# Row fetches between weight loads, gelu in later heads, first masked scores behind four preparations

### Which function is being tuned?

```python
p = z @ w_in                                   # u | q | f | i | og | ga | gb, 1024 columns each
# state-space branch
y = s_re @ c_re - s_im @ c_im + d * u          # scan over the tokens, 64 groups of 16 channels
y = gelu(y)
y_a = y * sigmoid(y @ w_glu)
# gated recurrent branch: 8 heads of 128, chunks of 16 tokens
scores = where(causal, q_in @ k_in.T, 0)
o = scores @ v + q_in @ state
state = dec * state + k_out.T @ v
y_b = rmsnorm(o) * norm_g * silu(og)
merged = sigmoid(ga) * (y_a @ w_ssm_proj) + sigmoid(gb) * (y_b @ w_hgrn_proj)
h = h + merged @ w_out
```

### What was edited?

SyncE loads three og weights ahead of the row fetches instead of two, then puts the 64 row fetches in five runs (8, 16, 16, 16 and 8) between the loads of the remaining og weights; before, 48 of them stood in one run. ScalarE applies gelu in the iterations h = 4, 5 and 6 (three, three and two slices) instead of h = 1 to 4 (two each), and waits for all rows at h = 4 instead of h = 1. VectorE takes the first head's masked copy of the scores behind four calls of `into_gates` instead of seven.

```diff
@@ SyncE
-            loads("og", 0, 2)
+            loads("og", 0, 3)
             sp.wait_ge(ys_out, 16 * KD)
-            for k in range(6):
-                y_rows(k)
-            loads("og", 2, 3)
-            y_rows(6)
-            loads("og", 3, 4)
+            y_rows(0)
+            for j in range(3, 6):
+                loads("og", j, j + 1)
+                y_rows(2 * j - 5)
+                y_rows(2 * j - 4)
+            loads("og", 6, 7)
             y_rows(7)
-            loads("og", 4, 8)
+            loads("og", 7, 8)
@@ ScalarE, in the loop over heads
-                if h == 1:
+                if h == 4:
                     act.wait_ge(yT_in, 16 * KD * KD)
-                if 1 <= h <= 4:
-                    for k in (2 * h - 2, 2 * h - 1):
+                if 4 <= h < 7:
+                    for k in range(3 * h - 12, min(3 * h - 9, KD)):
                         act.activation(y5[:, k, :], y5[:, k, :], ACT.Gelu_apprx_tanh).then_inc(gelu_done, 1)
@@ VectorE
                 into_gates(h)
                 if h == 0:
                     decays(0, 1)
-                if h == 6:
+                if h == 3:
                     own_scores(0)
```

### What does the profiler show before the change?

One profiled execution on the slowest core, in us unless ns is written; L12 is line 12 of the kernel. 1 busy time (PEld: TensorE's weight loads), 2 busy tenths in 40 slices (PEclk: granted clock), 3 DMA queues, 4 the chain that ended last, 5 costly groups with the idle time before them and its releaser, 6 DMA issues.

```text
span 1739.7 us, 32474 instructions
## 1 busy us (share of the span) xinstructions
PE 1684.5 (97%) x12801; PEld 1494.7 (86%) x12801; DVE 1098.1 (63%) x1761; ACT 748.0 (43%) x1115; POOL 301.1 (17%) x289
## 2 busy tenths in 40 slices
PE   5999999999999999899999999999999999999998
PEld 4776666888888888899999999999999999989986
DVE  6767586777674678856868663344753766655633
ACT  4479574555332342632323544356223643323323
POOL 2122395220000003441015221110102000000002
PEclk8999999999999999999999999999999999999999
DMA  9454633343333332363336752233543233232332
GB/s 314 122 141 102 182 110 93 102 115 103 98 96 97 93 97 78 89 168 121 121 101 171 213 135 93 93 119 88 159 124 87 74 96 97 85 97 85 96 96 74
DMA packets 321168, 201.19 MB, mean 116 GB/s; under 512 B 51280, under 2 KB 303815, under 8 KB 320919
## 3 DMA queue, kind: packets, MB, share of 16 engines
q1 hardware_dynamic: 300976, 160.79, 32.7%
q0 software_dynamic: 7952, 24.83, 4.7%
q10 hardware_dynamic: 12118, 13.88, 2.3%
HBM read 177.75 MB, written 17.24 MB: 112 GB/s over the span
## 4 chain that ended last, share of the span: by engine, by line
PE 79%; DVE 8%; ACT 5%; SPq 2%; issue 2%; DMA 2%; POOL 1%; ACTq 0%; DVEq 0%; POOLq 0%
PE ps L1486 65%; DVE wlo L2214 2%; SPq L865 2%; PE ps L1627 1%; PE ps L1799 1%; PE ps L1686 1%; PE ps L1809 1%; ACT whi L923 1%; PE ps L1825 1%; DMA stage<-in_w_in_dram 1%; PE ps L1603 1%; PE ps L2057 1%; PE ps L2151 1%; DMA xrow<-in_x_dram 1%; SPq L714 1%
## 5 line engine op out<-in xcount | busy, mean ns | idle before, releaser
L1486 PE MATMUL ps<-zhi,whi 128*128 128x258 f32 (+2 forms) x2072 | 638.4, 308 | 1.4 <-ACT ub L1219 0.7
L1486 PE MATMUL ps<-zlo,whi 128*128 128x258 f32 (+2 forms) x2072 | 633.7, 306 | 0.0
L1486 PE MATMUL ps<-zhi,wlo 128*128 128x258 f32 (+2 forms) x2072 | 632.3, 305 | 0.0
L1486 PEld LDWEIGHTS ps<-zhi,whi 128*128 128x128 f32 x2072 | 391.3, 189 | 27.2 <-issue 4.0
L2214 DVE TENSOR_TENSOR wlo<-stage,whi 128x1024 fp32r<-128x1024 f32 x256 | 326.2, 1276 | 133.3 <-ACT whi L923 121.1
L1486 PEld LDWEIGHTS ps<-zhi,wlo 128*128 128x128 f32 x2072 | 391.1, 189 | 18.1
L1486 PEld LDWEIGHTS ps<-zlo,whi 128*128 128x128 f32 x2072 | 390.5, 188 | 18.8 <-issue 0.5
L923 ACT ACTIVATE whi<-stage 128x1024 fp32r<-128x1024 f32 x256 | 269.4, 1054 | 298.5 <-PE ps L1486 242.0
L1486 PE MATMUL ps<-ghi,whi 128*128 128x512 f32 x340 | 134.7, 396 | 0.0
L1486 PE MATMUL ps<-glo,whi 128*128 128x512 f32 x340 | 134.2, 395 | 0.0
L1486 PE MATMUL ps<-ghi,wlo 128*128 128x512 f32 x340 | 134.0, 394 | 0.0
(11 more groups left out here) (449 smaller groups left out, 2809.1 us busy)
## 6 DMA issues: line engine op xcount, KB each, us to landing
stage<-in_w_up_dram SPq DMA_DIRECT2D x88, 512.0 KB, 3.8
stage<-in_w_in_dram SPq DMA_DIRECT2D x74, 512.0 KB, 4.1
stage<-in_w_down_dram SPq DMA_DIRECT2D x32, 512.0 KB, 4.0
ring<-in_w_ada_dram POOLq DMA_DIRECT2D x24, 512.0 KB, 4.3
adab<-in_w_ada_dram SPq DMA_DIRECT2D x16, 512.0 KB, 7.8
stage<-in_w_down_dram SPq DMA_DIRECT2D x16, 384.0 KB, 3.4
stage<-in_w_o_dram SPq DMA_DIRECT2D x8, 512.0 KB, 4.1
ring<-in_w_ada_dram SPq DMA_DIRECT2D x8, 512.0 KB, 4.3
```

Of the source, the lines that this page charges most:

```text
L1486: last = pe.matmul(out, w(a, k), x(k, t0, t1), start=(k == 0 and a is whi and x is x_hi), stop=(k == ks - 1 and a is wlo))
```

### What were the times without the change?

| what | value |
|---|---|
| median of 3 runs | 1742.71 us (1739.53 to 1743.68) |
| the profiled execution's own time | 1741.52 us |
| its span | 1739.7 us |
| TensorE matmul busy | 1684.5 us, 97% of the span |
| VectorE busy | 1098.1 us, 63% |
| ScalarE busy | 748.0 us, 43% |
| GpSimd busy | 301.1 us, 17% |
| chain that ended last: TensorE / VectorE / ScalarE / SyncE issue | 79% / 8% / 5% / 2% |
| mean granted TensorE clock | 0.992 of full speed |

### What was expected?

The prediction took TensorE, busy almost without a gap, to bound the kernel. Gains of 3.5 to 4.4 us against a charge of about 1 us made some 3 us less: 1739.5 us, between 1735.5 and 1743.0.

### Did it help?

About level: a run takes 0.15% more time than it did.

The changed kernel took 1744.65 us (median of 21 runs, 1742.39 to 1747.53), the kernel before 1742.10 us (21 runs): a ratio of 1.0015, with a 95% interval of 1.0010 to 1.0021. It is 2.6 us slower. Timed once more beside two of the experiments the ratio was 1.0008 (0.9998 to 1.0018), so the loss is one to three microseconds; the second set alone would not show one.

A forecast was written before the change was run, and what follows sets the result against it.

The forecast's parts named there:

- The early third and fourth loads and masks give back 3.5 to 4.4 us: Last value projections to first heads: TensorE waits of 1.1, 0.7, 0.8 us and about 0.9 us of clock saved, perhaps more.
- The first masked scores behind four preparations save 0.8 us: First head: second scores no longer wait 0.8 us for a masked copy standing behind seven head preparations.
- Moving the gelu costs nothing: ScalarE in the later heads: it has idle time there, so the moved gelu costs 0 us.
- The seventh load is issued near 1030 and lands near 1035, and its lateness costs about 1 us: Third head's scores: og load behind sixteen-fetch runs of 9.4 us; its split delays heads_out(0) on ScalarE, charged about 1 us.
- the way to the other side: Late og loads stall TensorE in both heads, its clock falls again, all gain is lost; time near 1745 us.
- The sum of 3 us less: Whole kernel: 3.5 to 4.4 us given back, about 1 us charged for late loads, some 3 us less.

The follow-up runs named there:

- two of the experiments: The changed kernel with the gelu put back into heads one to four, 1743.51 us, and with the first masked scores put back behind seven preparations, 1743.22 us.

### Why was the prediction wrong?

The main cause of the measured outcome is the seventh og load. SyncE issues it only at 1031.2 us, behind two runs of sixteen row fetches; it lands at 1035.5, and ScalarE splits it before it copies the first head's output out of PSUM, so the third head's scores wait 3.9 us, and the granted clock falls to 0.50 behind that pause (7.04 instead of 5.75 us for the gate job that follows the scores). With that one load moved ahead of its last sixteen fetches, and nothing else altered, the kernel took 1737.7 us instead of 1743.8 to 1744.7, a ratio of 0.9976 (0.9967 to 0.9985) to the kernel before; the wait and the low clock were gone from its trace.

- *The early third and fourth loads and masks give back 3.5 to 4.4 us.* Right in total: at the first head's values TensorE was 4.35 us ahead of the kernel before. The four waits were gone (value copy 0.9 us, first head's second scores 0.8, key copy 1.1, second head's first scores 0.7). The terms were met partly by luck: the clock gave 1.5 us where the sum had 0.9, since it counted the scores (2.01 us before, 1.09 at full clock) and not the gate job behind them (6.33 and 5.75), and a wait of 0.65 us at the second head's own masks, which the sum did not have, took about as much back.
- *The first masked scores behind four preparations save 0.8 us.* Not by themselves: without the new fetch order 0.6 of the 0.8 us came back as a longer wait at the key copy, 1.7 us instead of 1.1; and with the new order, putting the masks back moved the time by 0.6 us, less than its uncertainty.
- *Moving the gelu costs nothing.* Borne out as far as the runs resolve it: with the gelu put back the time was 1743.5 us against 1743.8.
- *The seventh load is issued near 1030 and lands near 1035, and its lateness costs about 1 us.* This is the step that failed, in its price and not in its mechanism. The landing was met, at 1035.5 us (the working behind it, 1013 and twice 9.4, comes to 1031.8 for the issue, and 1031.2 was measured). No working was given for the 1 us. In the schedule of the kernel before, the third head's scores come at 1038.6, and the late load would cost nothing; with the gain forecast just ahead they were ready near 1034.3, and after the landing ScalarE still had the split, a gate, the issue of its store and two copies to do, which took until 1038.3. So that load set a floor of about 1038.3 us, and what was gained before it beyond that was lost. The term measured 3.9 us of waiting, and 1.5 us more for the clock (0.2 in the scores, 1.3 in the gate job) that the sum left out; the prediction named it only as the way to the other side, by stalls in two heads and a time near 1745 us. One long stall and one fall of the clock were enough for that time (1744.65).
- *The sum of 3 us less.* With 4.35 us gained and 5.5 lost, the traces give 1.15 us more, where 3 less was forecast. The medians gave 2.6 us more in one set of runs and 1.2 in another. What lies between is within the spread of single executions, several microseconds for either kernel; no part of it was traced to a cause. Likewise the new fetch order with gelu and masks left as they were came level with the kernel before (0.9990 to 1.0010), although its one traced execution, a slow one, shows a wait of 2.7 us and the low clock: how much of the loss an average execution takes is known only to about 2 us, and whether the gelu and the masks together add to it is open.

### What carries over to other kernels?

When a change makes the engine at the end of the chain arrive earlier, price every later wait against the new, earlier schedule: a load that was harmless for the old arrival becomes a floor that swallows the gain. In a queue that issues in order, count what stands ahead of each load; a run of small transfers between two loads delays the second by the whole run. If a lead disappears at one point of the trace, look there for the single instruction that comes last, and move that alone.

### What did the runs show of the hardware?

The issue of a small fetch (33 KB) takes 0.43 us of SyncE, and its data land 2.1 us after it (both medians). Sixteen of them took 7.77 us to issue, longer than the 4.28 us in which the 512 KB weight behind them landed. The Trainium skill, DMA: Bandwidth & Descriptors, section "Issuing engines are not separate DMA queues", says that the time a sequencer takes to initiate a DMA "is usually small relative to the DMA itself"; for one fetch the trace agrees (0.43 against 2.1 us). What the load behind a run of them waits for is the sum of their issues, 7.77 us here, and that was not small against its own 4.28 us.

The length of a pause alone did not decide the clock. In the kernel before, waits of 1.10 and 0.65 us with sixteen matmuls between them were followed by a granted clock of 0.50:

```profile
1020.00:1022.00 2.00, 2.00 (x11) 2.00 (x11) 0.73 (x1) 1.54 (x2) 0.33 (x1) 0.50 0.94 294
```

After the 3.9 us pause of the changed kernel it fell to 0.50 too, and after a pause of 2.7 us in the kernel that has only the new fetch order (scores 2.01 us, gate job 7.56 us). After one of 2.5 us at the same place, in the changed kernel with the masked scores put back, it stayed at 1.00 (1.09 and 5.77 us), and so it did in that trace after a wait of 1.8 us in the first head. These are single executions, so what decided it is open; between the pauses of 2.7 and 2.5 us it made 2.7 us. Two levels were seen in this stretch, 0.50 and 1.00, with mixed values only in windows next to a change of level; the Trainium skill, TensorE: Matmul & The Clock Gate, section "What's actually happening", names the same two levels and no other, and the traces agree.
